# Up projections with both input halves in one 512-column matmul

### What does this kernel compute?

```python
# layers 0 and 1
hn = rms_norm(h, norm_mlp_g[layer])
h = h + jnp.square(jax.nn.relu(hn @ mlp_w1[layer])) @ mlp_w2[layer]
# layers 2 and 3
u = causal_dwconv(x @ w_up, conv_w, conv_b)      # three taps
val, gate = jnp.split(u, 2, axis=-1)
f = (jax.nn.silu(gate) * val) @ w_down
x = layer_norm(ALPHA * x + f, ln2_g[layer], ln2_b[layer])
```

### Which lines change?

High and low half of the input lie side by side in one tile `xs`. For each weight tile the high half is multiplied once by both (512 columns, a bank of its own for each of the two output blocks of a chunk), and the low half by the high input (256 columns, added to the first half of that bank). VectorE then adds the two halves of a bank into SBUF (`fold`, once for each bank), and relu or the taps go from there into PSUM. In the gated MLP the silu goes to SBUF, and the order of ScalarE's and VectorE's work in a round is changed.

```diff
-        xs_hi = sb("xs_hi", [P, DT, T], F32R)
-        xs_lo = sb("xs_lo", [P, DT, T], F32R)
+        xs = sb("xs", [P, DT, 2, T], F32R)
+        xs_hi, xs_lo = xs[:, :, 0, :], xs[:, :, 1, :]
...
+            def dense_beside(name, rows, first=0, wait=None, tiles_in=tuple(range(8))):
+
+                for i in range(first, rows):
+                    c = START[name] + i
+                    hi, lo = chunk(c)
+                    o = [claim(pe, (name, i)), claim(pe, (name, i, "second"))]
...
+                    for j, k in order:
...
+                        s = slice(j * P, (j + 1) * P)
+                        mm(o[j][:, :], hi[:, k, s], xs[:, k, :, :].rearrange("p a t -> p (a t)"), start=(k == tiles_in[0]), stop=False,
+                           skip_group_check=True)
+                        last = mm(o[j][:, 0:T], lo[:, k, s], xs_hi[:, k, :], start=False, stop=(k == tiles_in[-1]), skip_group_check=True)
+                    used_up(last)
...
-            dense("up0", 16, first=4)
+            dense_beside("up0", 16, first=4)
...
-            dense("fup0", 22, wait="n5", pairs=True, tiles_in=TILES)
+            dense_beside("fup0", 22, wait="n5", tiles_in=TILES)
...
-                        af(tb[:, i % 2, :], o[:, :], ACT.Relu).then_inc(S("relu"), 1)
...
+                        else:
+                            evacuated(act, (name, i, "second"))
+                            af(o[:, :], tb[:, i % 2, :], ACT.Relu).then_inc(S("relu"), 1)
...
-                    o = full(act, (name, i))
+                    evacuated(act, (name, i, "second"))
...
-                        af(tb[:, i % 2, j * T:(j + 1) * T], o[:, j * T:(j + 1) * T], ACT.Identity,
+                        af(gate[i % 2][:, j * T:(j + 1) * T], tb[:, i % 2, j * T:(j + 1) * T], ACT.Identity,
...
-                        af(gate[a % 2][:, 0:T], tb[:, a % 2, T:2 * T], ACT.Silu).then_inc(S("silu"), 1)
+                        act.wait_ge(S("tapped"), HT2[name] + a + 1)
+                        af(sil[:, a % 2, :], gate[a % 2][:, T:2 * T], ACT.Silu).then_inc(S("silu"), 1)
+                        act.wait_ge(S("gated"), HT2[name] + a + 1)
+                        af(hT_hi[:, a, :], gate[a % 2][:, 0:T], ACT.Copy).then_inc(S("hidden_hi"), 1)
...
+            def fold(name, i):
+
+                for j, key in enumerate([(name, i), (name, i, "second")]):
+                    o = full(dve, key)
+                    ins = v.tensor_reduce(tb[:, i % 2, j * T:(j + 1) * T], o[:, :].rearrange("p (a t) -> p t a", a=2), AX.X, ALU.add)
+                    if j or name in HT2:
+                        drained(ins, key)
...
+                    if 4 <= i < 16:
+                        fold(name, i)
+                    if i >= 1:
+                        low(i - 1)
...
-                        v.tensor_tensor(gate[a % 2][:, 0:T], t, gate[a % 2][:, 0:T], ALU.mult).then_inc(S("gated"), 1)
+                        dve.wait_ge(S("tapped"), hb2(name) + a + 1)
+                        v.tensor_tensor(gate[a % 2][:, 0:T], sil[:, a % 2, :], gate[a % 2][:, 0:T], ALU.mult).then_inc(S("gated"), 1)
                     if i < 22:
...
+                        fold(name, i)
                     if i >= 1:
                         dve.wait_ge(S("gated"), hb2(name) + a + 1)
                         dve.wait_ge(S("hidden_hi"), hb + a + 1)
...
+                    if i < 22:
+                        u = tb[:, i % 2, :].rearrange("p (j t) -> p j t", j=2)
+                        t = gate[i % 2][:, :].rearrange("p (j t) -> p j t", j=2)
+                        dve.wait_ge(S("tap2"), tp + 2 * i + 2)
+                        for tap in (1, 2):
+                            for j in range(2):
...
+                                ins = v.scalar_tensor_tensor(t[:, j, tap:T], u[:, j, 0:T - tap],
```

More of the change, by code:

```diff
@@ L318, in dense @@
                     after(i)
+            def dense_beside(name, rows, first=0, wait=None, tiles_in=tuple(range(8))):
[3 more added lines that the diff above has]
+                    o = [claim(pe, (name, i)), claim(pe, (name, i, "second"))]
+                    stepwise = i == 0 and wait is not None
+                    order = [(j, k) for k in tiles_in for j in range(2)] if stepwise else [(j, k) for j in range(2) for k in range(8)]
+                    for j, k in order:
+                        if stepwise and j == 0 and k % 2 == 0:
+                            pe.wait_ge(S("xs_ready"), XS[wait] - 3 + tiles_in.index(k) // 2)
+                        s = slice(j * P, (j + 1) * P)
[3 more added lines that the diff above has]
+                    used_up(last)
+                    filled_by_chunk((name, i), c)
+                    filled_by_chunk((name, i, "second"), c)
             def half_views(c):
@@ L806, in _ @@
             opened("up1", "n3", (6, 0, 5, 1), lambda: token_sums(3))
-            dense("up1", 16, first=4)
+            dense_beside("up1", 16, first=4)
             down("down1", 32, HT["up1"], 2, {})
@@ L1046, in _ @@
             keep_gate_banks("fup1")
-            dense("fup1", 22, wait="n7", pairs=True, tiles_in=TILES)
+            dense_beside("fup1", 22, wait="n7", tiles_in=TILES)
             down_by_tokens("fdown1", 22, HT["fup1"], 8)
@@ L1185, in high @@
                     o = bank[made[("turn", i, n)][0]]
-                    af(xs_hi[:, 2 * n:2 * n + 2, :].rearrange("p a b -> p (a b)"), o[:, :], ACT.Copy).then_inc(S("xs_hi"), 1)
+                    af(xs_hi[:, 2 * n:2 * n + 2, :], o[:, :].rearrange("p (a b) -> p a b", a=2), ACT.Copy).then_inc(S("xs_hi"), 1)
                 affine(2)
@@ L1208, in mlp @@
                             cut(START[name] + i + AHEAD)
-                        o = full(act, (name, i))
-                        if i >= 2:
-                            act.wait_ge(S("squared"), SQ[name] + i - 1)
-                        af(tb[:, i % 2, :], o[:, :], ACT.Relu).then_inc(S("relu"), 1)
+                        o = bank[made[(name, i)][0]]
+                        if opened and i < 4:
+                            full(act, (name, i))
+                            if i >= 2:
+                                act.wait_ge(S("squared"), SQ[name] + i - 1)
+                            af(tb[:, i % 2, :], o[:, :], ACT.Relu).then_inc(S("relu"), 1)
+                        else:
+                            evacuated(act, (name, i, "second"))
+                            af(o[:, :], tb[:, i % 2, :], ACT.Relu).then_inc(S("relu"), 1)
             def load_rows(n):
@@ L1237, in gated @@
                     if i >= 1:
-                        evacuated(act, (name, a))
-                        if a >= 2:
-                            act.wait_ge(S("hidden_ready"), HT[name] + a - 1)
-                        af(gate[a % 2][:, 0:T], tb[:, a % 2, T:2 * T], ACT.Silu).then_inc(S("silu"), 1)
+                        act.wait_ge(S("tapped"), HT2[name] + a + 1)
+                        af(sil[:, a % 2, :], gate[a % 2][:, T:2 * T], ACT.Silu).then_inc(S("silu"), 1)
+                        act.wait_ge(S("gated"), HT2[name] + a + 1)
+                        af(hT_hi[:, a, :], gate[a % 2][:, 0:T], ACT.Copy).then_inc(S("hidden_hi"), 1)
                     if i < 22:
@@ L1248, in gated @@
                         load_rows(n)
-                    if i >= 1:
-                        act.wait_ge(S("gated"), HT2[name] + a + 1)
-                        af(hT_hi[:, a, :], gate[a % 2][:, 0:T], ACT.Copy).then_inc(S("hidden_hi"), 1)
             def chunks(name, n):
@@ L1718, in norm @@
                     o = bank[made[("turn", i, n)][0]]
-                    rest(xs_lo[:, 2 * n:2 * n + 2, :].rearrange("p a b -> p (a b)"), o[:, :],
-                         xs_hi[:, 2 * n:2 * n + 2, :].rearrange("p a b -> p (a b)")).then_inc(S("xs_ready"), 1)
+                    rest(xs_lo[:, 2 * n:2 * n + 2, :], o[:, :].rearrange("p (a b) -> p a b", a=2),
+                         xs_hi[:, 2 * n:2 * n + 2, :]).then_inc(S("xs_ready"), 1)
                     dve.wait_ge(S("xs_ready"), XS[f"n{i}"] - 3 + at)
@@ L1752, in mlp @@
                         v.tensor_tensor(o[:, :], tb[:, i % 2, :], o[:, :], ALU.mult).then_inc(S("squared"), 1)
-                    if i >= 1:
-                        low(i - 1)
                     if i == 2:
@@ L1764, in gated @@
                     if i >= 1:
-                        t = tb[:, a % 2, 0:T]
                         dve.wait_ge(S("silu"), hb2(name) + a + 1)
-                        evacuated(dve, (name, a))
-                        v.tensor_tensor(gate[a % 2][:, 0:T], t, gate[a % 2][:, 0:T], ALU.mult).then_inc(S("gated"), 1)
+                        dve.wait_ge(S("tapped"), hb2(name) + a + 1)
+                        v.tensor_tensor(gate[a % 2][:, 0:T], sil[:, a % 2, :], gate[a % 2][:, 0:T], ALU.mult).then_inc(S("gated"), 1)
                     if i < 22:
[L1771 to L1784, removed]
+                        fold(name, i)
                     if i >= 1:
@@ L1789, in gated @@
                             .then_inc(S("hidden_ready"), 1)
```

(10 more changed lines are left out.)

### Where does the old version spend its time?

How to read it: one execution, slowest core, us unless ns; L and a number is a source line. 1 busy time by engine, 2 the same in 40 slices (tenths; PEclk the granted TensorE clock), 3 DMA queues, 4 the chain that set the end, 5 groups by cost and what they waited for, 6 DMA issues and landing times.

```text
span 1289.9 us, 22283 instructions
## 1 busy us (share of the span) xinstructions
PE 1226.5 (95%) x8846; PEld 1143.1 (89%) x8846; DVE 536.4 (42%) x948; ACT 671.7 (52%) x920; POOL 957.2 (74%) x750
## 2 busy tenths in 40 slices
PE   4899999999989999999999998999998898999997
PEld 4788999999968999999987778999887776999985
DVE  4866331110485242110543745744204646464502
ACT  5366555443665555343544346666536555565541
POOL 5856679979843879889695346998895844898893
PEclk9799999999989999999999798999998998999999
DMA  6563345554431445545553124464453432555451
GB/s 260 196 181 103 131 160 208 189 187 169 173 121 38 163 160 200 195 162 196 196 176 126 66 96 157 173 229 170 180 205 131 164 131 99 180 212 195 168 193 33
DMA packets 33140, 208.69 MB, mean 162 GB/s; under 512 B 3432, under 2 KB 7656, under 8 KB 8472
## 3 DMA queue, kind: packets, MB, share of 16 engines
q1 hardware_dynamic: 29728, 199.22, 43.1%
q10 hardware_dynamic: 3320, 8.14, 2.0%
HBM read 206.29 MB, written 1.59 MB: 161 GB/s over the span
## 4 chain that ended last, share of the span: by engine, by line
POOL 55%; issue 24%; PE 17%; DVE 2%; ACT 1%; DMA 0%; POOLq 0%; DVEq 0%; SPq 0%; ACTq 0%
POOL w_lo L2317 55%; PE bank L284 5%; PE bank L286 5%; PE bank L285 5%; ACT w_hi L1069 0%; DMA raw<-stream 0%; DVE stats L1658 0%; ACT arena L1505 0%; PE bank L1011 0%; ACT h L1167 0%; DVE bank L1672 0%; POOLq L2314 0%; PE bank L1026 0%; DVE arena L2257 0%; DVE stats L1666 0%
## 5 line engine op out<-in xcount | busy, mean ns | idle before, releaser
L2317 POOL TENSOR_TENSOR w_lo<-raw,w_hi 128x512 fp32r<-128x512 f32 x744 | 954.4, 1322 | 312.5 <-ACT w_hi L1069 312.2
L284 PE MATMUL bank<-xs_hi,w_hi 128*128 128x256 f32 x1648 | 477.6, 290 | 23.7 <-POOL w_lo L2317 17.3
L285 PE MATMUL bank<-xs_lo,w_hi 128*128 128x256 f32 x1648 | 473.6, 287 | 0.0
L286 PE MATMUL bank<-xs_hi,w_lo 128*128 128x256 f32 x1648 | 473.3, 287 | 0.0
L1069 ACT ACTIVATE w_hi<-raw 128x2048 fp32r<-128x2048 f32 x186 | 354.5, 1913 | 194.5 <-PE bank L286 159.4
L284 PEld LDWEIGHTS bank<-xs_hi,w_hi 128*128 128x128 f32 x1648 | 324.1, 197 | 30.6 <-issue 30.0
L285 PEld LDWEIGHTS bank<-xs_lo,w_hi 128*128 128x128 f32 x1648 | 324.2, 197 | 0.4 <-issue 0.2
L286 PEld LDWEIGHTS bank<-xs_hi,w_lo 128*128 128x128 f32 x1648 | 323.9, 197 | 0.0
L284 PE MATMUL bank<-hT_hi,w_hi 128*128 128x256 f32 x680 | 194.6, 286 | 2.1 <-issue 1.9
L286 PE MATMUL bank<-hT_hi,w_lo 128*128 128x256 f32 x680 | 192.3, 283 | 0.0
L285 PE MATMUL bank<-hT_lo,w_hi 128*128 128x256 f32 x512 | 144.9, 283 | 0.0
(11 more groups left out here) (312 smaller groups left out, 1409.2 us busy)
## 6 DMA issues: line engine op xcount, KB each, us to landing
raw<-stream SPq DMA_DIRECT2D x186, 1024.0 KB, 4.8
arena<-ln_rows ACTq DMA_DIRECT2D x4, 1024.0 KB, 5.7
arena<-vec_scratch ACTq DMA_DIRECT2D x8, 256.0 KB, 8.7
con<-consts SPq DMA_DIRECT2D x1, 1288.0 KB
h<-x SPq DMA_DIRECT2D x1, 1024.0 KB, 4.9
out<-h SPq DMA_DIRECT2D x4, 256.0 KB, 2.4
con<-pool_mat ACTq DMA_DIRECT2D x1, 768.0 KB, 8.4
vec_scratch<-vec_row ACTq DMA_DIRECT2D x1, 512.0 KB
```

Of the source, the lines that this page charges most:

```text
L284: mm(out, lh, rh, start=start, stop=False, skip_group_check=True)
L285: mm(out, lh, rl, start=False, stop=False, skip_group_check=True)
L286: return mm(out, ll, rh, start=False, stop=stop, skip_group_check=True)
L2317: ins = nc.gpsimd.tensor_tensor(w_lo[:, slot_c].rearrange("p a b -> p (a b)")[:, part], raw[:, slot_r, part], w_hi[:, slot_c].rearrange("p ...
```

### How fast was the old version?

| | |
|---|---|
| time, median of 3 runs | 1281.08 us (1280.11 to 1282.68) |
| span of the profiled execution | 1289.9 us |
| TensorE matmul busy | 1226.5 us (95%) |
| GpSimd busy | 957.2 us (74%) |
| ScalarE busy | 671.7 us (52%) |
| VectorE busy | 536.4 us (42%) |
| chain that ended last, by engine | GpSimd 55%, issue 24%, TensorE 17% |

### What was expected?

TensorE, never resting inside up projections, was taken as the bound: 6 to 7 us kept of 10.5 gated, plus 5.7 squared-relu less about 1, sum about 11 us faster; 1270 us predicted, range 1261 to 1289.

### Faster or slower?

Change in run time: +0.7%.

The changed kernel took 1286.75 us (median of 7 runs, 1281.28 to 1299.8) where the kernel before took 1280.11 us (median of 7, 1279.84 to 1282.68): ratio 1.007, 95% interval 1.004 to 1.010, slower by less than one per cent, with the whole interval above 1.

The account below looks back on a forecast made before the run.

Parts of the forecast that it names:

- that wait: Squared-relu up projections: two banks per chunk are claimed while the first four results still hold theirs, costing about 1 us.
- The gain of a wide matmul: Up projections on TensorE: a chunk falls from 5.69 to 5.45 us, 0.24 us less; 16 us at most over all chunks.
- The gated projections: 44 chunks of the two gated MLPs: 10.5 us from shorter TensorE work, of which 6 to 7 us is kept.
- a loop between VectorE and ScalarE: Gated MLPs: 5.28 us of operations plus some 0.35 us between them, 5.6 us a round, above TensorE's 5.45.
- The fold: VectorE, each chunk: priced like a 512-element operation at 0.70 us, 1.4 us a chunk; about 1.0 us each would mean 1292 us.
- the handing over: Gated MLPs, between VectorE's and ScalarE's operations: gaps of about 0.1 us, some 0.35 us a round.
- the slack of the six banks: Gated MLPs: six banks let TensorE run up to three chunks ahead, absorbing part of the lag.

### Why the prediction failed

**The main cause.** The forecast was about 11 us faster; the kernel became about 6.6 us slower, above all because TensorE waits for a PSUM bank at the start of both squared-relu up projections. The prediction priced that wait at about 1 us; it cost 12.8. Four results are made first, in another way; twelve plain chunks follow, and each of these now claims two banks at once. The second plain chunk gets banks 5 and 6, and bank 5 still holds the third of the four results, which VectorE lets go late, behind a reciprocal of 1.75 us. TensorE stood 4.97 us from one matmul to the next, where 0.12 us is usual, and then went on at the lower of its two clocks, 1.2 in place of 2.4 GHz (granted clock 0.50 from 168 to 170 us, 0.83 as the mean of the 10 us around the restart): in the first MLP a pair of matmuls every 0.64 us in place of 0.35 for five pairs. From start to start the first two plain chunks took 10.50 and 7.23 us in the first MLP, 10.51 and 7.59 in the second, where each took 5.76 before: 6.2 and 6.6 us lost. The other ten, at 5.65 and at 5.55 us, gave back 1.1 and 2.1 us. That is the 5.2 and 4.4 us by which the stages grew. With the change in the squared-relu MLPs alone the kernel took 1294.15 us, ratio 1.009 (1.006 to 1.012). Exchanging two bank numbers took the wait down to 1.40 us, kept the clock at full speed, and brought the first two chunks to 6.93 and 6.14 us and the stages from 98.2 and 97.5 us to 93.6 and 92.6, about what they took before (93.1); the whole kernel's ratio went from 1.007 to 0.998 (0.995 to 1.001). The prediction had seen the place ("two banks per chunk are claimed while the first four results still hold theirs") and put 1 us on it without working it out. It should have written down which banks the chunk gets, what holds each, and where in VectorE's order that is let go. The trace before had the times: the second plain chunk began at 173.5 us there, and VectorE let the third result go at 178.9, 5.4 us later.

**The gain of a wide matmul.** The prediction took 0.24 us from each chunk, from counts of matmuls in a window of 30 us, which also counts those that overlap its edges. The distances of starts give it without that error. In the kernel before, TensorE in an up projection and in a token-wise down projection:

```profile
835.00 0.28 PE L284 MATMUL bank<-xs_hi,w_hi 128*128 128x256 f32 x1
835.12 0.28 PE L285 MATMUL bank<-xs_lo,w_hi 128*128 128x256 f32 x1
...
835.36 0.28 PE L284 MATMUL bank<-xs_hi,w_hi 128*128 128x256 f32 x1
...
930.27 0.39 PE L284 MATMUL bank<-w_hi,hT_hi 128*128 128x512 f32 x1
930.50 0.39 PE L285 MATMUL bank<-w_lo,hT_hi 128*128 128x512 f32 x1
```

and in the changed kernel, in the first gated up projection:

```profile
844.78 0.40 PE L332 MATMUL bank<-xs,w_hi 128*128 128x512 f32 x1
845.01 0.28 PE L334 MATMUL bank<-xs,w_lo 128*128 128x256 f32 x1
845.13 0.40 PE L332 MATMUL bank<-xs,w_hi 128*128 128x512 f32 x1
```

Three narrow ones take 0.36 us a tile; a wide and a narrow one take 0.35. From chunk to chunk, where TensorE does not wait, it is 5.76 us before, at every place, and after it is 5.65 us in some stages and 5.55 in others (0.353 or 0.347 us a tile), 0.11 or 0.21 us less. So 68 chunks could give 7 to 14 us, where the prediction had 16. What decides between the two rates was not found; one stage can have either in different runs, and in one kernel the rate changed within a stage.

**The gated projections.** Here the forecast was 6 to 7 us faster and the stages became 2.2 and 5.2 us shorter, but that the numbers are close is luck: two errors cancel. The prediction took 10.5 us for the matmuls and gave some 4 of it back to a loop between VectorE and ScalarE of 5.6 us a round, longer than a chunk on TensorE. The matmuls gave less, and the loop took nothing back. One round of it in the changed kernel:

```profile
844.03 0.43 DVE L1799 TENSOR_TENSOR bank<-sil,bank 128x256 f32<-128x256 f32 x1 [0.45 <-ACT sil L1263]
844.37 1.28 DVE L1760 TENSOR_REDUCE tb<-bank 128x256 f32<-128x512 f32 x2
...
845.69 1.06 ACT L1251 ACTIVATE bank<-tb,par 128x256 f32<-128x256 f32 x2 [0.81 <-DVE tb L1760]
...
846.78 2.06 DVE L1814 SCALAR_TENSOR_TENSOR bank<-tb,par,bank 128x255 f32<-128x255 f32 x4 [0.80 <-ACT bank L1251]
...
848.87 0.39 ACT L1263 ACTIVATE sil<-bank 128x256 f32<-128x256 f32 x1 [0.28 <-DVE bank L1814]
849.29 0.43 DVE L1799 TENSOR_TENSOR bank<-sil,bank 128x256 f32<-128x256 f32 x1 [0.45 <-ACT sil L1263]
```

From product to product it is 5.26 us, less than the 5.55 of a chunk. The fold was priced right (0.70 for 0.682 us); what was too long is the handing over, 0.03 to 0.04 us at a time where the prediction took about 0.1, and operations that follow each other on VectorE overlap in their records. Two rounds of each stage took 9.3 us, because VectorE then also applies the gain and bias of the layer norm before (two operations of 2.2 to 2.3 us), and the folds then came up to 7.4 us behind their chunks; TensorE did not stand even so, so the slack of the six banks was there as predicted. After the first one, every chunk but one (5.70 us) went at one of the two rates of the matmuls alone. 21 chunks at 0.11 us are the 2.2 us of the first stage; 21 at about 0.2 us, and 1.0 us in the first chunk (8.39 us before, 7.42 after), are the 5.2 us of the second. That 1.0 us is not the change's: the same first chunk took 7.31 us in the kernel before when one small norm operation was rewritten, and 8.46 in the changed one with the two banks exchanged.

**What the prediction did not have.** After the first gated down projection a layer norm runs on VectorE while GpSimd still subtracts. One operation of it, 128x1 with two tensor operands in SBUF, took 0.81 us before and 4.43 us after, and the stretch from that projection to the next gated one grew by 4.4 us. It took 4.43, 5.54 and 4.47 us in the three kernels with the changed gated projection and this form of the operation, and 0.81 and 0.82 us in the two with the old projection. Written with one tensor operand and scalars it took 0.21 us under the same run of GpSimd's, and the gap from the end of that down projection to the next matmul fell from 11.3 to 6.7 us (7.2 before).

**The sum.** From the traces: 5.2 + 4.4 us lost in the squared-relu stages (the bank waits with their slow clock, less what their other chunks gave back), 2.2 + 5.2 us gained in the gated ones, 4.4 us for the held norm, 0.9 us less over the stretches that are left: 5.8 us slower from the first up projection to the end, and 6.6 us slower in the medians. With the norm's operation rewritten and most of the bank wait edited away the changed kernel took 1273.95 us where the kernel before took 1281.01, ratio 0.9945 (0.9924 to 0.9966). Half of that is not the change's: the kernel before with its norm rewritten in the same way took 1277.54 us. Side by side, with the norm rewritten in both and most of the bank wait gone, wide matmuls are worth about 3.6 us here by the medians of ten runs each, 2.8 us by the means.

### What carries over to other kernels?

When a step starts to claim two buffers where it claimed one, write out which buffers the first few steps get, what holds each at that time and which operation lets it go; a wait there costs its length and the slower clock after it. Take the price of a pipelined operation from the distance of starts, not from a count in a window, when the gain is a few per cent of it. Before an edit that shortens a stage, look at what runs beside the next one: a small VectorE operation with two SBUF operands can be held for several us while GpSimd works without a break.

### What did the runs show of the hardware?

A VectorE operation with two tensor operands in SBUF can be held for several GpSimd instructions in a row. One of the longest holds in these traces is that of an operation of 512 elements, 0.8 to 1.5 us where it is not held so long. In the kernel before, with GpSimd's run beside it:

```profile
39.16 8.79 DVE L1826 TENSOR_TENSOR arena<-arena 128x512 f32<-128x512 f32 x1
```
```profile
29.93 17.46 POOL L2317 TENSOR_TENSOR w_lo<-raw,w_hi 128x512 fp32r<-128x512 f32 x14
```

It ends at 47.95, just behind GpSimd's run (47.39). Of the eight profiled kernels four show this operation at 8.5 to 9.5 us, and in these 139 to 144 us pass to the first up projection; in the other four it is short and 133 to 134 us pass, whatever was edited later in the program. Such a difference would be a large part of the scatter between single runs; runs without a trace cannot show it. The Trainium skill ("SBUF — State Buffer", section "Who interferes with whom") says that "A DVE instruction with two SBUF inputs contends with a GpSimd instruction that reads SBUF". In its section "Summary: rules for kernel authors" the Trainium skill says that of the two the one that issues second blocks until the first finishes. These traces agree on who contends: the form with one tensor operand was never held (0.21 us in all eight places of the changed kernel with the norm rewritten, four of them inside a run of GpSimd's). They differ on how long: 4.43 us is more than three subtractions of about 1.3 us. What lets the operation in at a border between two subtractions in one run (0.81 us) and not in the next was not found.
